# A two-block transformer kernel with its small waits moved: banks for head transposes, halved weight splits, and another tile order in the second output projection

### Which function is being tuned?

```python
def first_block(x, ...):
    h = rms_norm(x, norm1_w)
    x = x + hybrid_mixer(h, ...)          # 4 heads of chunkwise mLSTM, 4 heads of differential attention
    h = rms_norm(x, norm2_w)
    return x + hierarchical_moe(h, ...)   # 32 experts, top 2, silu(x@gate) * (x@up) @ down

def second_block(x, p, ...):
    z = x @ w_in                          # pool part 512, query 512, key 128, value 128 columns
    mix = concat([pool_mixer(u_pool), sliding_window_attention(q, k, v)]) @ w_out
    h = layer_norm(ALPHA * x + mix, ln1_g, ln1_b)
    ff = square(relu(h @ w_ff1)) @ w_ff2  # 1024 -> 4096 -> 1024
    h = layer_norm(ALPHA * h + ff, ln2_g, ln2_b)
    gate = sigmoid(h @ w_ple_gate + b_ple_gate)
    return h + gate * (p @ w_ple)
```

### What does the change do?

Nothing of the computation changes; instructions change their place or their bank.

- First attention: the transposes of finished tiles (`final_d`, `final_m`) write into the bank of the outputs that they follow, no longer into the bank of the transposed probabilities. ScalarE loads its exponential table ahead of the pipeline, and the split of the unit with index 5 moves from steps 0 and 1 to 2 and 4 (its low part from 2 and 3 to 3 and 5).
- Router: one of the filler products moves behind the ranking product.
- Start of the second block: the eight `last_rows` products use banks 4 to 7 and stand in two lots, behind the query piece and behind the first key and value piece. One high part moves ahead of two small copies.
- Second attention: the low part of `mix0` is made in four halves over steps 7 to 10 instead of two wholes at 7 and 8; the split of `mix1` moves into steps 15 to 17 from behind the loop.
- Second output projection: TensorE finishes both halves of tile 0 before the other tiles of half 0. VectorE norms tile 0, then takes the residuals of half 0 of tiles 1 to 3, then the low parts of the feed-forward unit, then tile 1.
- Last gate loop: VectorE's addition of the bias for tile n+1 stands behind the output of tile n, no longer ahead of it.

```diff
         w_hi = sem("w_hi")
+        half_lo = sem("half_lo")
         w_lo = sem("w_lo")
...
                 left(pe, ("O", i, "d"))
-                transposes(("F", i, "d"), AT_BANK, ND, HEADS)
+                transposes(("F", i, "d"), O_BANKS[i % 2], ND, HEADS)
 
...
                 pe.wait_ge(fin_ready, i + 1)
-                transposes(("F", i, "m"), AT_BANK, NM, HEADS)
+                transposes(("F", i, "m"), O_BANKS[i % 2], NM, HEADS)
 
...
                 left(pe, ("pt", t))
-            for n in range(4):
+            for n in range(3):
                 extra(n)
...
             fill_turn(ins, "rank")
-            for n in range(4, 6):
+            for n in range(3, 6):
                 extra(n)
...
                 t, c = divmod(r, 2)
-                o = open_turn(pe, ("xr", r), jobs[0] % 2)
-                jobs[0] += 1
+                o = open_turn(pe, ("xr", r), 4 + r % 4)
                 for n, v in enumerate((YWH, YWL)):
...
             piece("q2", 0, 0, 24)
+            for r in range(TT):
+                last_rows(r)
             piece("kv2", 0, 0, 24)
+            for r in range(TT, 2 * TT):
+                last_rows(r)
             piece("kv2", 1, 0, 24)
...
             jobs[0] += 1
-            for r in range(2 * TT):
-                last_rows(r)
             pe.wait_ge(wp_in, 16)
...
 
-            for t in range(TT):
-                fill_turn(mixed_in(0, t, (0, 7)), ("o2", 0, t))
+            for c, t in ((0, 0), (1, 0), (0, 1), (0, 2), (0, 3), (1, 1), (1, 2), (1, 3)):
+                if c and t == 0:
+                    pe.wait_ge(w2_hi, 2 * SPLIT_2.index("mix1") + 2)
+                    pe.wait_ge(w2_lo, 2 * SPLIT_2.index("mix1") + 2)
+                fill_turn(mixed_in(c, t, (4, 5, 6, 7, 3, 2, 1, 0) if c else (0, 7)), ("o2", c, t))
+                if c and t:
+                    turn_ln1(t - 1)
             last_turn["mix0"] = ("o2", 0, TT - 1)
-            pe.wait_ge(w2_hi, 2 * SPLIT_2.index("mix1") + 2)
-            pe.wait_ge(w2_lo, 2 * SPLIT_2.index("mix1") + 2)
-            for t in range(TT):
-                fill_turn(mixed_in(1, t, (4, 5, 6, 7, 3, 2, 1, 0)), ("o2", 1, t))
-                if t:
-                    turn_ln1(t - 1)
             last_turn["mix1"] = ("o2", 1, TT - 1)
...
 
+            act.preload_act_table(ACT.Exp)
             act.wait_ge(zeroed, 16 * TT)
...
                     normed_out(len(NORMED) - 1)
-                if n in (0, 1):
-                    hi_1(5, n)
                 if n in (8, 9):
...
                     filled_out(n // 2)
+                if n in (2, 4):
+                    hi_1(5, n // 2 - 1)
                 if 5 <= n < 21 and (n - 5) % 4 == 0:
...
             leave(act.activation(VT, filled(act, ("kv2", 1)), ACT.Copy), ("kv2", 1))
+            part_hi(2, 0)
             leave(act.activation(K2S, filled(act, "k2s"), ACT.Copy), "k2s")
             leave(act.activation(V2, filled(act, "vt").rearrange("p (t d) -> p t d", t=TT), ACT.Copy), "vt")
-            part_hi(2, 0)
             part_hi(2, 1)
...
                     part_hi(3, n - 6)
+                if n in (15, 16):
+                    part_hi(4, n - 15)
                 if n >= 6 and (n - 6) % 4 == 0:
...
             act.dma_start(LNG1, A["ln1_g_2"].to_broadcast([P, D])).then_inc(ln_in, 16)
-            part_hi(4, 0)
-            part_hi(4, 1)
 
...
                     mixed(n - 1)
-                if n in (2, 3):
-                    lo_1(5, n - 2)
+                if n in (3, 5):
+                    lo_1(5, n // 2 - 1)
                 if n in (10, 11):
...
 
-            def part_lo(j, p):
+            def part_lo(j, p, piece=None):
                 u = SPLIT_2[j]
                 a, n = p * part_size(u), part_size(u)
+                if piece is not None:
+                    a, n = a + piece * n // 2, n // 2
                 vec.wait_ge(w2_hi, 2 * j + p + 1)
-                vec.tensor_tensor(raw_of(u, a, n, ring_r), raw_of(u, a, n), hi_of(u, a, n).bitcast(F32),
-                                  ALU.subtract).then_inc(w2_lo, 1)
+                ins = vec.tensor_tensor(raw_of(u, a, n, ring_r), raw_of(u, a, n), hi_of(u, a, n).bitcast(F32), ALU.subtract)
+                if piece == 0:
+                    ins.then_inc(half_lo, 1)
+                else:
+                    if piece == 1:
+                        vec.wait_ge(half_lo, 2 * (j - 3) + p + 1)
+                    ins.then_inc(w2_lo, 1)
 
...
                     probabilities(n - 1)
-                if n in (7, 8):
-                    part_lo(3, n - 7)
+                if 7 <= n < 11:
+                    part_lo(3, (n - 7) // 2, (n - 7) % 2)
+                if n in (16, 17):
+                    part_lo(4, n - 16)
                 if n >= 6 and (n - 6) % 4 == 0:
...
                         pool_rest(g)
-            part_lo(4, 0)
-            part_lo(4, 1)
 
...
                 left(vec, ("xr", r))
-            for t in range(TT):
-                residual(0, t, ("o2", 0, t))
-                half_stats(t, 0, "o2")
-            ff_unit_lo(0)
             vec.wait_ge(ln_in, 32)
             for t in range(TT):
+                if t < 2:
+                    for k in range(1 if t == 0 else TT - 1):
+                        residual(0, t + k, ("o2", 0, t + k))
+                        half_stats(t + k, 0, "o2")
+                if t == 1:
+                    ff_unit_lo(0)
                 residual(1, t, ("o2", 1, t))
...
                 s = slice(c * 512, (c + 1) * 512)
-                if n + 1 < 2 * TT:
-                    gate_in_(n + 1)
                 vec.wait_ge(gate_act, n + 1)
...
                 vec.tensor_tensor(OUT2[:, c, t, :], OUT2[:, c, t, :], X[:, t, s], ALU.add).then_inc(out_ready, 1)
+                if n + 1 < 2 * TT:
+                    gate_in_(n + 1)
 
...
```

### What does the profiler show before the change?

The page is one execution under the profiler, slowest core; times in us unless marked ns, Lnnn a source line. Parts: engine busy times, 40 slices in busy tenths (PEclk is TensorE's granted clock), DMA queues, the critical chain, the costliest instruction groups (busy, mean ns, idle before and its releaser), DMA issues.

```text
span 1467.5 us, 20106 instructions
## 1 busy us (share of the span) xinstructions
PE 1409.8 (96%) x6753; PEld 1074.4 (73%) x6754; DVE 964.4 (66%) x1169; ACT 773.9 (53%) x963; POOL 196.4 (13%) x233
## 2 busy tenths in 40 slices
PE   6999999999899999999999999999899999999998
PEld 6887667455577777776777767666788888888886
DVE  6854443354999999999989988674854324353185
ACT  5443434123689999998989983453244222342131
POOL 2021001000222222222212220052000000000000
PEclk8999999999999999999999999999999999999999
DMA  9131114306699999999999987012222133134131
GB/s 345 58 115 58 58 45 166 153 16 224 229 404 411 404 415 410 408 417 400 413 409 414 403 325 266 0 58 82 85 94 101 71 115 114 59 115 158 59 114 58
DMA packets 60965, 302.55 MB, mean 206 GB/s; under 512 B 9700, under 2 KB 11810, under 8 KB 48108
## 3 DMA queue, kind: packets, MB, share of 16 engines
q1 hardware_dynamic: 49420, 282.15, 49.0%
q10 hardware_dynamic: 6288, 11.44, 2.3%
q0 software_dynamic: 5200, 8.18, 1.7%
HBM read 291.74 MB, written 18.87 MB: 212 GB/s over the span
## 4 chain that ended last, share of the span: by engine, by line
PE 73%; DMA 5%; DVE 5%; issue 2%; ACT 2%; POOL 0%; DVEq 0%; ACTq 0%; SPq 0%; POOLq 0%
PE ps L744 13%; PE ps L1025 12%; PE ps L1010 11%; PE ps L783 7%; DMA ring<-in_w_gate 4%; PE ps L776 4%; PE ps L594 4%; PE ps L845 3%; PE ps L1059 3%; PE ps L753 3%; PE ps L524 2%; PE ps L917 2%; PE ps L475 2%; DMA ring<-in_w_in 1%; PE ps L733 1%
## 5 line engine op out<-in xcount | busy, mean ns | idle before, releaser
L2119 DVE TENSOR_TENSOR ring_r<-ring,hi 128x2048 fp32r<-128x2048 f32 (+1 forms) x224 | 431.3, 1981 | 18.9 <-ACT hi L1559 16.6
L1559 ACT ACTIVATE hi<-ring 128x2048 fp32r<-128x2048 f32 (+1 forms) x224 | 362.9, 1662 | 13.4 <-DMA ring<-in_w_gate 8.8
L2131 DVE TENSOR_TENSOR ring_r<-ring,ring_two 128x2048 fp32r<-128x2048 f32 (+1 forms) x46 | 102.2, 2259 | 112.7 <-ACT ring_two L1577 112.6
L1577 ACT ACTIVATE ring_two<-ring 128x2048 fp32r<-128x2048 f32 (+1 forms) x46 | 83.9, 1868 | 130.1 <-PE ps L1025 121.5
L744 PE MATMUL ps<-ring_r,XTS 128*128 128x512 f32 x512 | 128.8, 394 | 3.1 <-DVE XTS L2124 2.2
L1229 POOL TENSOR_TENSOR rsv<-msv,half 128x1 f32<-128x1 f32 (+2 forms) x32 | 33.2, 1039 | 723.3 <-DVE msv L1745 703.3
L1025 PE MATMUL ps<-ring_two,ats 128*128 128x512 f32 x512 | 126.5, 389 | 0.0
L744 PE MATMUL ps<-hi,XTS 128*128 128x512 f32 x512 | 126.5, 389 | 0.0
L783 PE MATMUL ps<-hi,HIDS 128*64 128x512 f32 x512 | 123.7, 394 | 0.0
L524 PE MATMUL ps<-ring_r,ring_r 128*128 128x512 f32 x448 | 116.3, 409 | 3.5 <-ACT M L1455 2.8
L744 PEld LDWEIGHTS ps<-ring_r,XTS 128*128 128x128 f32 x512 | 96.9, 190 | 26.5 <-issue 4.2
(11 more groups left out here) (350 smaller groups left out, 2186.0 us busy)
## 6 DMA issues: line engine op xcount, KB each, us to landing
ring<-in_w_up SPq DMA_DIRECT2D x32, 2048.0 KB, 18.8
ring<-in_w_gate SPq DMA_DIRECT2D x32, 2048.0 KB, 17.1
ring<-in_w_down SPq DMA_DIRECT2D x32, 2048.0 KB, 17.1
ring<-in_w_ff SPq DMA_DIRECT2D x16, 2048.0 KB, 7.8
ring<-in_w_in SPq DMA_DIRECT2D x9, 2048.0 KB, 13.5
ring<-in_w_out SPq DMA_DIRECT2D x4, 2048.0 KB, 9.5
results<-M SPq DMA_DIRECT2D x4, 1024.0 KB, 16.8
ring<-results SPq DMA_DIRECT2D x8, 512.0 KB, 7.4
```

Source lines behind the costliest of these rows:

```text
L1559: act.activation(HI[u][:, c], ring[:, s, c], ACT.Copy).then_inc(w_hi, 1)
L1577: act.activation(hi_of(u, a, part_size(u)), raw_of(u, a, part_size(u)), ACT.Copy).then_inc(w2_hi, 1)
L2119: vec.tensor_tensor(ring_r[s][:, c], ring[:, s, c], HI[u][:, c].bitcast(F32), ALU.subtract).then_inc(w_lo, 1)
L2131: vec.tensor_tensor(raw_of(u, a, n, ring_r), raw_of(u, a, n), hi_of(u, a, n).bitcast(F32), ALU.subtract).then_inc(w2_lo, 1)
```

### How long did it take before?

| | value |
|---|---|
| median of three runs | 1471.12 us |
| profiled execution | 1469.85 us, span 1467.5 us |
| TensorE matmuls busy | 1409.8 us (96% of the span) |
| VectorE busy | 964.4 us (66%) |
| ScalarE busy | 773.9 us (53%) |
| TensorE on the chain that ended last | 73% of the span |
| first pipeline (first attention) | about 60 to 330 us of the span |
| second attention | about 930 to 1030 us |
| half 1 of the second output projection and first norm | about 1030 to 1076 us |
| last matmul to the end of VectorE's work | 1461.5 to 1465.0 us |

### What happened to the run time?

Run time went down by 1.2%.

The changed kernel took 1454.21 us, the median of four runs, against 1470.97 us before on the same chip: a ratio of 0.9883 (95% interval 0.9843 to 0.9923). Timed once more with six runs it took 1454.81 us against 1468.45 us, a ratio of 0.9915 (0.9892 to 0.9939). The two intervals overlap between 0.9892 and 0.9923, a gain of 11 to 16 us. The profiled execution took 1456.88 us with a span of 1454.7 us. The forecast was 1459.6 us, with a range from 1454 to 1467 us. All ratios here are those of the timed runs of both kernels on one chip, and gains are worked out from them on 1471 us; a quotient of the two medians can differ a little.

A forecast was written before the change was run, and what follows sets the result against it. TensorE was taken as the bound, its matmuls filling 96% of the span; terms of 5.9 + 1.5 + 3 + 1.5 + 0.5 + 1.5 = 13.9 us, taken as 11.5 us, gave 1459.6 us, range 1454 to 1467 us.

The forecast's parts named there:

- term for the first attention: First attention: waits for copies out of the transposes' bank and most of a filler's wait go, 7.4 us together.
- discount: Whole kernel: some removed waits reappear behind other releasers, so the sum of 13.9 us was taken as 11.5 us.
- halving the low parts in the second attention: Second attention: low parts in halves return about 3 us of 4.2 us lost to late probabilities and a slower clock.
- bank waits of 5.9 us: First attention: transposes of finished tiles no longer wait for ScalarE's copies (3.2 us) and VectorE's copies (2.7 us).
- the filler's wait: First attention: early table load and later split remove 1.5 us of the 2.8 us wait for a filler's eviction.
- 1.7 us for the clock: Second attention: 5.5 us behind the longest wait for probabilities ran at a granted clock of 0.69, costing about 1.7 us.
- the router order and the rows in two lots: Router and start of the second block: the new order and the split rows may give 1.5 us.
- the last loop: Last gate loop: the changed place of VectorE's bias addition may give 0.5 us.
- the norm's wait: Second output projection: tile 0's 3.8 us wait becomes about 3.4 us at tile 1; mix1 weights earlier, net gain 1.5 us.

### Why was the prediction right in its direction and wrong in its sizes?

**The main cause is the first attention.** Its three edits (finished tiles transposed into the outputs' bank, the exponential table loaded early, a weight split moved to later steps) alone took 8.5 us off in one measurement (ratio 0.9942, 0.9922 to 0.9962) and 11.8 us in another, on another chip (0.9920, 0.9899 to 0.9941); in each trace with them the stretch from its first score product to its last output product took 181.1 to 181.2 us instead of 191.7. All other edits together took off 3.4 us (0.9977, 0.9959 to 0.9995).

Two steps of the prediction failed. Its term for the first attention was too small, 7.4 us where 10.5 us were measured, and this with a discount that did not apply there put the forecast too high; and halving the low parts in the second attention, priced at 3 us, gave nothing.

**Predicted: bank waits of 5.9 us and 1.5 us of the filler's wait go, 7.4 us.** The mechanism was right. With the transposes of finished tiles in the outputs' bank and nothing else changed, the seven waits for copies were gone and the stretch was 6.8 us shorter. The early table load and the moved split together gave 3.7 us more, where 1.5 us had been counted. The term was undersized: 10.5 us were measured, of which 7.8 us are waits (10.4 us before, 2.6 us after) and about 2.7 us the rest. That rest goes with the clock, which the prediction priced in the second attention and not here: TensorE's busy time in the stretch fell from 181.4 to 178.6 us with the same number of products. Busy time in two stretches at the start of the first attention (stretch, length, busy time of TensorE, its weight loads, VectorE, ScalarE and GpSimd, granted clock, DMA share, GB/s), before:

```profile
121.00:137.00 16.00, 13.81 (x62) 10.30 (x61) 7.11 (x18) 9.41 (x20) 1.64 (x1) 0.92 0.39 132
137.00:217.00 80.00, 75.37 (x342) 50.98 (x342) 39.58 (x90) 30.24 (x80) 3.04 (x3) 0.99 0.09 32
```

and after:

```profile
124.00:136.50 12.50, 12.50 (x61) 9.46 (x60) 4.79 (x17) 6.28 (x19) 1.64 (x1) 1.00 0.49 169
136.50:212.00 75.50, 74.04 (x340) 50.50 (x339) 41.58 (x91) 31.44 (x78) 3.04 (x3) 1.00 0.08 28
```

The clock is 0.92 and 0.99 before and 1.00 after. 16 us at 0.92 and 80 us at 0.99 are worth about 16 x 0.08 + 80 x 0.01 = 2.1 us.

The first steps also show what delayed the filler's eviction, that is, ScalarE's copy of a filler product out of its bank. ScalarE's timeline before, start and duration:

```profile
125.56 1.28 ACT L1441 ACT_TABLE_LOAD   x1 [3.46 <-DVE st L1875]
...
127.55 1.91 ACT L1373 ACTIVATE ring_r<-ring 128x2048 fp32r<-128x2048 f32 x1
...
130.61 1.93 ACT L1373 ACTIVATE ring_r<-ring 128x2048 fp32r<-128x2048 f32 x1
132.41 0.62 ACT L1455 ACTIVATE M<-ps 128x512 f32<-128x512 f32 x1
```

One table load and two halves of a weight split, 5.1 us, stood ahead of the eviction that TensorE waited for. The Trainium skill (ScalarE: Activation LUTs, "What ACT_TABLE_LOAD costs") gives about 1283 ns for such a load whatever the set; the trace agrees with 1.28 us.

**Predicted: 2.4 us come off the sum because removed waits reappear.** In the first attention they hardly did: 0.3 us came back there and 0.9 us ahead of transposes for the router, in a stretch that still became 0.5 us shorter (42.7 to 42.1 us). Waits did reappear later, 2.1 us ahead of the second attention's first scores and 1.7 us inside it.

**Predicted: halved low parts return 3 us in the second attention, where TensorE waits for probabilities. This step failed.** From its first transpose to its last output product, three profiles of the changed code took 83.2 to 83.6 us; four profiles of the old code took 84.0, 82.4, 82.4 and 82.4. These profiles show no gain there. TensorE's waits for probabilities (in brackets, behind start and duration of the transposes that waited), before:

```profile
965.34 0.66 PE L870 MATMUL ps<-ident,M 128*128 128x128 f32 x4 [0.59 <-DVE M L2235]
...
970.24 0.66 PE L870 MATMUL ps<-ident,M 128*128 128x128 f32 x4 [0.25 <-DVE M L2235]
...
976.55 0.44 PE L870 MATMUL ps<-ident,M 128*128 128x128 f32 x2 [1.66 <-DVE M L2235]
```

and after:

```profile
955.63 0.66 PE L870 MATMUL ps<-ident,M 128*128 128x128 f32 x4 [0.59 <-DVE M L2244]
...
975.90 1.08 PE L870 MATMUL ps<-ident,M 128*128 128x128 f32 x4 [1.70 <-DVE M L2244]
```

The first wait stayed at 0.59 us: no low part of the weights had caused it, as in the trace before the first of the two in this pipeline starts at 965.20 us, behind the awaited probabilities. The second went, and the third came back two tiles later at 1.70 us. There the fourth half stood on VectorE ahead of the low parts of the attention's and the pool's output (`mixl_att`, `mixl_pool`) and the next scores and probabilities (VectorE's timeline after):

```profile
969.78 2.05 DVE L2135 TENSOR_TENSOR ring_r<-ring,ring_two 128x1024 fp32r<-128x1024 f32 x1
...
971.75 0.68 DVE L2264 TENSOR_TENSOR mixl_att<-ps,mixh 128x512 fp32r<-128x512 f32 x1
...
972.36 0.73 DVE L2249 SCALAR_TENSOR_TENSOR mixl_pool<-ps,prm,mixh 128x512 fp32r<-128x512 f32 x1
973.01 0.74 DVE L2227 SCALAR_TENSOR_TENSOR M<-ps,M 128x256 f32<-128x256 f32 x2
...
975.24 0.61 DVE L2244 TENSOR_SCALAR M<-M,st 128x256 f32<-128x256 f32 x2
```

With that half moved one step on, the wait was 0.83 us, the clock stayed at 1.00 and the stretch took 81.1 us, 2.1 us less than the changed kernel's 83.2; this is one profile. The prediction summed the old waits and did not ask what else VectorE had to do in the steps that the halves moved into. It also took 1.7 us for the clock from one profile. Behind the old wait of 1.7 us the next 5.5 us ran at 0.69 in that profile and at 1.00 in the three others of the old code, which are 1.6 us faster over the stretch; behind the new wait they ran at 0.69 in all three profiles of the changed code.

**Predicted: 1.5 us from the router order and the rows in two lots, 0.5 us from the last loop.** In the traces the fillers and the router took 21.1 us with the old order (mean of 22.0, 20.4, 20.4, 21.6) and 19.5 us with the new (20.4, 18.6, 20.0, 18.9): TensorE's wait for a result of VectorE there was 2.0 us in each old profile and 0.3 us in each new one. The start of the second block took 34.7 us with the old order and 33.2 us with the new, although new waits of 1.4 and 0.7 us stand ahead of its scores. What it gained came from the clock. Busy time from the first score product to the first transpose of the second attention, before:

```profile
928.56:939.15 10.59, 10.59 (x39) 7.39 (x39) 9.26 (x18) 2.24 (x11) 0.00 (x0) 0.78 0.00 0
```

and after:

```profile
920.47:929.45 8.98, 8.27 (x37) 5.54 (x37) 7.56 (x16) 5.72 (x14) 0.00 (x0) 1.00 0.00 0
```

The four profiles with all eight of the small products that add the last rows standing in one block ahead of these scores have a clock of 0.75 to 0.78 here, the four with them in two lots 1.00; TensorE's busy time, on nearly the same products, is 10.59 and 8.27 us in these two lines. Both places together are worth about 3 us. The last loop gave 0.6 us: the span ended 5.4 us after the last matmul, before 6.0 us.

**Predicted: in the output projection the norm's wait moves from tile 0 to tile 1 at about 3.4 us, net gain 1.5 us.** The wait came as said, 3.4 us, behind the same 4.49 us of low parts on VectorE. The stretch took 38.4 us in the mean of four old profiles and 35.8 us in four new ones, 2.7 us less. TensorE's idle time in it fell by 1.4 us (5.35 to 3.95 us), close to the 1.5 us predicted: 1.0 us of waiting for mix1's weights, which the other tiles of half 0 now fill, and 3.4 instead of 3.8 us for the norm. The rest goes with the clock, which varies between executions here (0.91 to 0.95 old, 0.91 to 1.00 new) and was not counted.

**Sum.** The predicted gain was 11.5 us; the whole change measured 1 - 0.9883, or 17.2 us, and then 1 - 0.9915, or 12.5 us. On the 1471.12 us before that is 1453.9 us, just below the range, and 1458.6 us, inside it. By the stretches of the traces the terms are 10.5 us for the first attention (predicted 7.4), none and rather -0.6 us for the second (3), 3.1 us for the router and the start of the second block (1.5), 2.7 us for the output projection (1.5) and 0.6 us for the last loop (0.5): 16.3 us, with no discount of 2.4 us. That the second measurement came within 1 us of the forecast is luck: the second attention's 3 us stood in for gains that the prediction had too small elsewhere. The parts measured alone give 8.5 + 3.4 = 11.9 us. What stays open is the size of the later edits: by the traces they should give about 6 us, part of it from a clock that varies between executions, while whole runs show 3.4 us with these edits alone (0.7 to 6.0 us) and 2.0 us between the whole change and the first attention alone, and an expert stage that varied by 4.1 us between profiles (515.0 to 519.1 us) is too unsteady to settle it.

### What carries over to other kernels?

A wait for a PSUM bank is removed by using a bank that is already read by the time it is asked for; look for pairs of producers that share a bank in the same step though another bank is idle. When work is split and spread over later steps, list what the engine already does in each of those steps, since the last piece lands ahead of the next critical result. Price a wait with the clock behind it, and take that from several profiles where there are several.

### What did the runs show of the hardware that was not expected?

VectorE and GpSimd took turns in the second attention of the changed kernel. Timeline of both engines, start and duration:

```profile
964.59 1.21 DVE L2135 TENSOR_TENSOR ring_r<-ring,ring_two 128x1024 fp32r<-128x1024 f32 x1
964.60 2.35 POOL L1347 TENSOR_TENSOR M<-M 128x512 f32<-128x512 f32 x1
...
969.65 1.10 POOL L1342 TENSOR_TENSOR M<-M 128x508 f32<-128x508 f32 x1
969.78 2.05 DVE L2135 TENSOR_TENSOR ring_r<-ring,ring_two 128x1024 fp32r<-128x1024 f32 x1
...
970.83 1.07 POOL L1345 TENSOR_TENSOR M<-M,inv 128x8 f32<-128x8 f32 x1
...
973.42 1.26 POOL L1347 TENSOR_TENSOR M<-M 128x512 f32<-128x512 f32 x1
```

A half of a low part (128x1024) takes 1.21 us when it starts first, and the GpSimd operation behind it 2.35 us instead of 1.26. When GpSimd starts first, the half takes 2.05 us: 969.78 to GpSimd's end at 970.75 is 0.97 us, and 0.97 + 1.21 = 2.18. For the other order it is 1.21 + 1.26 = 2.47. Both sums are within 0.15 us of what was measured, as if the engine that comes second waited for the whole of the first. The Trainium skill (SBUF — State Buffer, "Who interferes with whom") says that a VectorE instruction with two SBUF inputs contends with a GpSimd instruction that reads SBUF, and that the order of issue decides which of the two blocks; the trace agrees, with the 1.21 and 2.05 us of the half in the two orders. The prediction's price of the halves did not count GpSimd.

The granted clock is not the same after the same wait: behind 3.8 us of idle in the output projection, the next 10 us ran at 0.83 in one profile of the old code and at 0.72 in the three others.
